# One decoder layer on one core: the sample group's gated recurrence, per head against four heads on four partition groups

### What does this kernel compute?

```python
def hgrn2_recurrence(q, logf, v, s0):
    # S_t = diag(f_t) S_{t-1} + (1 - f_t) i_t^T ; o_t = S_t^T q_t
    # q, logf: (B, T, H, DK); v: (B, T, H, DV); s0: (B, H, DK, DV)
    ...
    def step(S, inp):
        bcum = jnp.cumsum(lf, axis=2)
        blast = bcum[:, :, -1:, :]
        k = -jnp.expm1(lf)
        qe = qb * jnp.exp(bcum)
        ke = k * jnp.exp(-bcum)
        kd = k * jnp.exp(blast - bcum)
        scores = jnp.where(mask, jnp.einsum('bhtk,bhsk->bhts', qe, ke), 0.0)
        o = (jnp.einsum('bhtk,bhkv->bhtv', qe, S)
             + jnp.einsum('bhts,bhsv->bhtv', scores, vb))
        S_new = jnp.exp(blast)[:, :, 0, :, None] * S + jnp.einsum('bhsk,bhsv->bhkv', kd, vb)
        return S_new, o
    ...

oa, s_new = hgrn2_recurrence(silu(qa), logf, ia, s0)
oa = oa * lax.rsqrt(jnp.mean(jnp.square(oa), axis=-1, keepdims=True) + RMS_EPS) * a_gnorm
```

### What was edited?

The sample recurrence handles the heads as two sets of four (u), one head on each group of 32 partitions. For the outputs the states are now the moving side: a product has 32 weight columns (the queries of one head, spread with zeros so that each sequence meets only its own rows) and the state's 128 columns, and four heads write to four partition groups of one bank. Two products with the identity turn the outputs back to the layout of before. The state sums take four heads' 32 rows each from four partition groups, into four of six PSUM banks. ScalarE scales the states in place, with 8 activations per head, and VectorE only adds the sums. Each head has a state buffer of its own, so all loads are issued early; the states are stored from these buffers, the first four behind the last of the late queries. GpSimd clears the spread-query buffer, copies the values onto four partition groups by transfers and lays them out by sequence once per set.

```diff
-    c["seqmask"] = tri & own
+    c["seqmask"] = np.tile(tri & own, (P // CH, 1))
...
-    c["ownseq"] = np.arange(ST)[:, None] // NS == np.arange(NB)[None]
+    c["ownseq"] = np.arange(P)[:, None] % ST // NS == np.arange(NB)[None]
...
-    scmS = place("scmS", [ST, H * ST])
-    smask = place("smask", [ST, CH])
-    ownseq = place("ownseq", [ST, NB])
+    scm4 = place("scm4", [P, 2, ST])
+    smask = place("smask", [P, CH])
+    ownseq = place("ownseq", [P, NB])
     assert cur[0] <= base_c, (cur[0], base_c)
     cur[0] = base_d
     abS, bcS, ebS, keS = (place(k, [P, H * ST]) for k in ("abS", "bcS", "ebS", "keS"))
-    kdS = place("kdS", [ST, H, P])
-    s0 = place("s0", [P, 4, NB, P])
-    vm = place("vm", [ST, 2, NB, P])
-    sn_new = place("sn_new", [P, 4, NB, P])
+    kd4 = abS[:, :].rearrange("p (u k) -> p u k", k=P)
+    v4 = place("v4", [P, 2, P])
+    vm4 = place("vm4", [P, 2, NB, P])
+    s0 = place("s0", [P, H, NB, P])
+    SKEW = ST + NS
+    qm = place("qm", [P, H, NB * SKEW])
+    o4 = bcS[:, :].rearrange("p (u v) -> p u v", v=P)
...
+    q_zero, q_v4, q_qm, q_dec, q_oc, q_ot = (sem(f"q_{k}") for k in ("zero", "v4", "qm", "dec", "oc", "ot"))
+    r_s0 = [sem(f"r_s0{i}") for i in range(H)]
     r_out = [sem(f"r_out{i}") for i in range(4)]
...
-    dss_bank = lambda m: 5 + m % 2
+    dss_bank = lambda m: (0, 1, 5, 6, 2, 3)[m % 6]
+    group4 = lambda i: slice(ST * i, ST * i + ST)
...
             def state_in(h):
-                sp.dma_start(s0[:, h % 4, :, :], dap(a["state_hgrn"], h * P * P, [[P, P], [H * P * P, NB], [1, P]])).then_inc(r_s0[h % 4], 16)
+                sp.dma_start(s0[:, h, :, :], dap(a["state_hgrn"], h * P * P, [[P, P], [H * P * P, NB], [1, P]])).then_inc(r_s0[h], 16)
...
             queries_out(0)
+            for h in range(4, H):
+                state_in(h)
             for d in range(D0 - 2, D0):
                 query_weights(d)
             queries_out(1)
-            for h in range(H):
-                if h in (1, 2):
-                    queries_out(h + 1)
-                sp.wait_ge(q_snew, 2 * (h + 1))
-                sp.dma_start(dap(o["s_sample"], h * P * P, [[P, P], [H * P * P, NB], [1, P]]), sn_new[:, h % 4, :, :]).then_inc(r_out[h % 4], 16)
-                if h + 4 < H:
-                    sp.wait_ge(q_o, h + 1)
-                    state_in(h + 4)
-                if h == 3:
-                    for g in range(2):
-                        sp.wait_ge(r["st"], 4 * (g + 1))
-                        sp.dma_start(dap(carry_d, 512 * g, [[H * P, P], [1, 512]]), r_bufs[g].st[4][:, :, :]).then_inc(r_cst, 16)
+
+            def state_out(h):
+                sp.wait_ge(q_snew, 8 * (h // 4) + 5 + h % 4)
+                sp.dma_start(dap(o["s_sample"], h * P * P, [[P, P], [H * P * P, NB], [1, P]]), s0[:, h, :, :]).then_inc(r_out[h % 4], 16)
+
+            for g in range(2):
+                sp.wait_ge(r["st"], 4 * (g + 1))
+                sp.dma_start(dap(carry_d, 512 * g, [[H * P, P], [1, 512]]), r_bufs[g].st[4][:, :, :]).then_inc(r_cst, 16)
+            queries_out(2)
             for g in range(2):
                 sp.wait_ge(r["mg"], g + 1)
                 for pair in (2 * g, 2 * g + 1):
                     sp.dma_start(dap(mix_d, pair * P * 2 * P, [[2 * P, P], [P, 2], [1, P]]), mg_0[:, 2 * pair:2 * pair + 2, :]).then_inc(r_mix, 16)
+            queries_out(3)
+            for h in range(4):
+                state_out(h)
             sp.wait_ge(q_mg, 1)
             for pair in range(H // 2):
                 sp.dma_start(dap(mix_d, TILES * P * H * P + pair * P * 2 * ST, [[2 * ST, P], [ST, 2], [1, ST]]),
                              mg_S[:, 2 * pair:2 * pair + 2, :]).then_inc(r_mix, 16)
+            for h in range(4, H):
+                state_out(h)
...
         @block.gpsimd
         def _(pool):
+            for i in range(4):
+                pool.dma_start(v4[group4(i), :, :], v_s[0:ST, TILES, :].rearrange("p (u i d) -> p u i d", i=4, d=P)[:, :, i, :]).then_inc(q_v4, 16)
+            nc.gpsimd.memset(qm[:, :, :], 0.0).then_inc(q_zero, 1)
             pool.wait_ge(r_own, 16)
-            for h in range(H):
-                if h >= 2:
-                    pool.wait_ge(q_dss, 2 * (h - 1))
-                nc.gpsimd.tensor_tensor(vm[:, h % 2, :, :], v_s[0:ST, TILES, P * h:P * h + P].unsqueeze(1).to_broadcast([ST, NB, P]),
-                                        ownseq[:, :].unsqueeze(2).to_broadcast([ST, NB, P]), ALU.mult).then_inc(q_vm, 1)
+            pool.wait_ge(q_v4, 64)
+            for u in range(2):
+                nc.gpsimd.tensor_tensor(vm4[:, u, :, :], v4[:, u, :].unsqueeze(1).to_broadcast([P, NB, P]),
+                                        ownseq[:, :].unsqueeze(2).to_broadcast([P, NB, P]), ALU.mult).then_inc(q_vm, 1)
 
...
             act.wait_ge(q_kdp, 1)
-            nc.scalar.activation(kdS[:, :, :], PS[0:ST, 512 * 5:512 * 7].rearrange("p (h k) -> p h k", k=P), ACT.Copy).then_inc(q_kdt, 1)
+            nc.scalar.activation(kd4[:, :, :], bank(5, 2 * P).rearrange("p (u k) -> p u k", k=P), ACT.Copy).then_inc(q_kdt, 1)
             queries(3)
             queries(4)
-            for n in range(2):
-                rec.squares(act, n)
-                queries(5 + n)
-                rec.inverse_root(act, n)
+
+            def decayed(h):
+                for b in range(NB):
+                    at = ST * h + NS * b + NS - 1
+                    last = nc.scalar.activation(s0[:, h, b, :], s0[:, h, b, :], ACT.Copy, scale=ebS[:, at:at + 1])
+                last.then_inc(q_dec, 1)
+
+            act.wait_ge(q_o, 1)
+            for h in range(4):
+                decayed(h)
+            rec.squares(act, 0)
+            queries(5)
+            rec.inverse_root(act, 0)
+            act.wait_ge(q_o, 2)
+            nc.scalar.activation(o4[:, :, :], bank(7, 2 * P, P, 256).rearrange("p (u v) -> p u v", v=P), ACT.Copy).then_inc(q_oc, 1)
+            rec.squares(act, 1)
+            decayed(4)
+            decayed(5)
+            queries(6)
+            rec.inverse_root(act, 1)
+            act.wait_ge(q_ot, 1)
+            nc.scalar.activation(bcS[:, :], bank(7, H * ST), ACT.Square).then_inc(q_sq, 1)
+            decayed(6)
+            decayed(7)
             queries(7)
-            act.wait_ge(q_o, H)
-            nc.scalar.activation(bcS[:, :], bank(7, H * ST), ACT.Square).then_inc(q_sq, 1)
...
             rec.masked(dve, c, 1)
-
-            def sample(h):
-                i = h % 4
-                if h >= 4:
-                    dve.wait_ge(r_out[i], 16)
-                dve.wait_ge(r_s0[i], 16 * (h // 4 + 1))
-                last = by_seq(ebS[:, ST * h:ST * h + ST])[:, :, NS - 1:NS].to_broadcast([P, NB, P])
-                c.step(nc.vector.tensor_tensor(sn_new[:, i, :, :], s0[:, i, :, :], last, ALU.mult))
-                for j in range(2):
-                    dve.wait_ge(q_dss, 2 * h + j + 1)
-                    c.step(nc.vector.tensor_tensor(sn_new[:, i, 4 * j:4 * j + 4, :], sn_new[:, i, 4 * j:4 * j + 4, :],
-                                                   bank(dss_bank(2 * h + j)).rearrange("p (b v) -> p b v", v=P), ALU.add), q_snew)
+            dve.wait_ge(q_zero, 1)
+            by_skew = qm[:, :, :].rearrange("p h (b t) -> p h b t", t=SKEW)
+            c.step(nc.vector.tensor_copy(by_skew[:, :, :, 0:NS], qS.rearrange("p h (b t) -> p h b t", t=NS)), q_qm)
+
+            def sample_sums(n):
+                u, j = n // 2, n % 2
+                for i in range(4):
+                    h, m = 4 * u + i, 4 * n + i
+                    dve.wait_ge(q_dec, h + 1)
+                    dve.wait_ge(q_dss, n + 1)
+                    new = s0[:, h, 4 * j:4 * j + 4, :]
+                    c.step(nc.vector.tensor_tensor(new, new, bank(dss_bank(m)).rearrange("p (b v) -> p b v", v=P), ALU.add), q_snew)
 
             for i in range(4):
                 rec.states(dve, c, 0, i)
-            dve.wait_ge(q_kdp, 1)
-            c.step(nc.vector.tensor_tensor(by_head(scmS[:, :]), by_head(bank(7, H * ST, ST, 256)), smask[:, :].unsqueeze(1).to_broadcast([ST, H, ST]), ALU.mult), q_scm)
+            dve.wait_ge(q_kdt, 1)
+            c.step(nc.vector.tensor_tensor(scm4[:, :, :], bank(5, 2 * ST, P, 256).rearrange("p (u t) -> p u t", t=ST),
+                                           smask[:, :].unsqueeze(1).to_broadcast([P, 2, ST]), ALU.mult), q_scm)
             for i in range(4):
                 rec.states(dve, c, 1, i)
-            for h in range(H):
-                sample(h)
-                if h in (1, 3):
-                    rec.normed(dve, c, h // 2)
+            rec.normed(dve, c, 0)
+            rec.normed(dve, c, 1)
+            sample_sums(0)
+            sample_sums(1)
             dve.wait_ge(q_rstd, 1)
             c.step(nc.vector.tensor_tensor(keS[:, :], keS[:, :], bank(7, H * ST), ALU.mult))
             c.step(nc.vector.tensor_scalar(mg_S[:, :, :], by_head(keS[:, :]), gn[:, 0:1], None, ALU.mult), q_mg)
+            sample_sums(2)
```

(83 more changed lines are left out.)

### What did one profiled run look like?

The page is one execution under the profiler, slowest core; times in us unless marked ns, Lnnn a source line. Parts: engine busy times, 40 slices in busy tenths (PEclk is TensorE's granted clock), DMA queues, the critical chain, the costliest instruction groups (busy, mean ns, idle before and its releaser), DMA issues. The chain is left out here.

```text
span 2487.6 us, 26843 instructions
## 1 busy us (share of the span) xinstructions
PE 1796.7 (72%) x8555; PEld 1027.0 (41%) x8555; DVE 1468.7 (59%) x2994; ACT 656.3 (26%) x1999; POOL 617.7 (25%) x578
## 2 busy tenths in 40 slices
PE   5999989967899677556678637476454558879654
PEld 2878436645555244431336303234110114537311
DVE  1000124337854668899678998469936996353664
ACT  1000011011375433334332325122221123121232
POOL 0000000100222232223342223243423223332342
PEclk8999998668989787855878658778556776575567
DMA  9347616355998899969999887999999999999797
GB/s 321 114 178 279 204 43 182 92 194 172 384 369 307 351 361 391 373 225 386 419 422 413 320 348 280 363 423 421 376 326 415 405 386 395 393 420 382 294 421 294
DMA packets 206926, 798.67 MB, mean 321 GB/s; under 512 B 23929, under 2 KB 88281, under 8 KB 133826
## 3 DMA queue, kind: packets, MB, share of 16 engines
q0 software_dynamic: 81280, 589.48, 59.4%
q1 hardware_dynamic: 115730, 187.04, 21.6%
q10 hardware_dynamic: 9776, 20.43, 2.6%
HBM read 770.47 MB, written 28.63 MB: 321 GB/s over the span
## 5 line engine op out<-in xcount | busy, mean ns | idle before, releaser
L1503 POOL DMA_INDIRECT uv<-in_peer_uv,eidr x512 | 552.4, 1079 | 1341.7 <-PE PS L1537 1110.7
L2029 DVE CUSTOM_DVE_ANT_0 uv<-uv,h2r 128x1024 f32<-128x1024 f32 x544 | 666.9, 1226 | 354.2 <-DMA uv<-in_peer_uv,eidr 279.5
L1537 PE MATMUL PS<-uv,dg 128*32 128x512 f32 x2176 | 470.1, 850 | 440.1 <-ACT dg L1842 417.9
L1537 PEld LDWEIGHTS PS<-uv,dg 128*32 128x32 f32 x2176 | 87.3, 127 | 670.8 <-ACT dg L1842 571.6
L1830 ACT ACTIVATE acts<-dots 128x2 f32<-128x2 f32 x272 | 55.1, 203 | 967.4 <-DVE dots L2029 964.8
L1669 PEld LDWEIGHTS PS<-h2T,wr 128*128 128x128 f32 x1280 | 200.2, 247 | 64.9 <-issue 43.9
L1669 PE MATMUL PS<-h2T,wr 128*128 128x128 f32 (+1 forms) x1280 | 212.3, 332 | 1.7 <-ACT h2T L1958 1.1
L1586 PE MATMUL PS<-htb,wr 128*128 128x416 f32 x384 | 145.9, 535 | 8.3 <-DMA wr<-in_w_late 8.2
L468 PE MATMUL PS<-hT,wb 128*128 128x272 f32 (+1 forms) x608 | 143.8, 399 | 2.8 <-PEq L136 2.8
L1842 ACT ACTIVATE dg<-fold,wts 128x32 f32<-128x32 f32 x544 | 140.9, 305 | 0.0
L468 PEld LDWEIGHTS PS<-hT,wb 128*128 128x128 f32 (+1 forms) x608 | 115.1, 190 | 34.3 <-issue 8.9
(11 more groups left out here) (377 smaller groups left out, 2274.4 us busy)
## 6 DMA issues: line engine op xcount, KB each, us to landing
wr<-in_w_oq SPq DMA_DIRECT2D x120, 512.0 KB, 9.0
wb<-in_w_in SPq DMA_DIRECT2D x15, 2048.0 KB, 10.1
w_ada_p<-in_w_ada POOLq DMA_DIRECT2D x16, 1024.0 KB, 8.0
wr<-in_w_late SPq DMA_DIRECT2D x24, 512.0 KB, 8.5
w_ada_b<-in_w_ada SPq DMA_DIRECT2D x8, 1024.0 KB, 23.5
h2r<-h_d ACTq DMA_DIRECT2D x32, 256.0 KB, 12.1
uv<-in_peer_uv,eidr POOLq DMA_INDIRECT x512, 12.0
kvr<-in_cache_kt SPq DMA_DIRECT2D x48, 128.0 KB, 11.3
```

Source lines behind the costliest of these rows:

```text
L1503: nc.gpsimd.indirect_dma_start(out=uv[j % RING][:, :], out_offset=None, in_=table, in_offset=bass.IndirectOffsetOnAxis(ids, 0)).then_inc(e ...
L1537: mm = nc.tensor.matmul(PS[row:row + ST, at:at + 512], dg[:, j % DR, :], uv[j % RING][:, D + 512 * half:D + 512 * half + 512], start=m == ...
L2029: c.step(nc.vector.tensor_tensor_reduce(out=uv[j % RING][:, 0:D], in0=uv[j % RING][:, 0:D], in1=h2r[:, q // HT % 2, g % 2, :], scale=1.0, ...
```

### How long did it take before?

| | |
|---|---|
| time, median of 3 runs | 2478.44 us (2465.49 to 2482.29) |
| the profiled execution: its own time / its span | 2489.47 us / 2487.6 us |
| mean granted TensorE clock of the span | 0.752 |
| PE / DVE / ACT / POOL busy, whole span | 72% / 59% / 26% / 25% |
| stretch 395 to 412 us: PE busy, granted clock | 17.00 of 17.00 us, 1.00 |
| stretch 425 to 450 us: PE / DVE / ACT busy, granted clock | 25.00 / 6.73 / 2.89 of 25.00 us, 0.73 |
| stretch 475 to 500 us: PE / DVE / ACT busy, granted clock | 24.61 / 9.02 / 0.36 of 25.00 us, 0.50 |
| stretch 500 to 520 us: PE busy, granted clock | 3.84 of 20.00 us, 0.50 |
| stores of the new states: issue to landing, 512 KB each | 3.2 / 3.4 / 4.5 us (min / median / max) |

### What did the forecast say?

The prediction took TensorE's list to bound the stage: 37 us saved there, 11 us given back at the end, net 26 us, so 2478 - 26 = 2452 us, expected between 2436 and 2471.

### What happened to the run time?

Change in run time: -1.4%.

| | before | after |
|---|---|---|
| time, median (all runs beside each other) | 2480.36 us (4 runs, 2465.49 to 2494.48) | 2447.56 us (4 runs, 2443.88 to 2450.22) |
| ratio | | 0.9856, 95% interval 0.9824 to 0.9888 |
| span of the profiled execution | 2487.6 us | 2445.7 us |
| first product of the next stage | 507.38 us | 465.53 us |
| from there to the end of the span | 1980.2 us | 1980.2 us |

The kernel is 1.4% faster, 36 us by the ratio (27.8 to 43.7 us of 2480.36). In the two profiled executions the whole difference, 41.9 us, lies in this stage: the next one starts 41.85 us earlier, and what follows takes 1980.2 us in both.

A forecast was written before the change was run, and what follows sets the result against it.

The forecast's parts named there:

- That TensorE's list is the bound, and VectorE and ScalarE are off the path: Stage from about 380 to 500 us: TensorE has no gap; VectorE's 54.0 us wait is off the path, ScalarE's work hides.
- ScalarE's 64 scalings: State scaling on ScalarE: 0.30 us each, 19 us in all, hidden in 50 us in which it was idle.
- That products on four groups overlap, of output partitions and of input rows alike: Sample recurrence on TensorE: four groups run side by side; outputs 8 us, state sums 6 us, turning back about 1 us.
- count of 68 output products: Sample outputs: 68 new products, or 136 records of 128 columns at 0.037 us, 5 us in all before clock and weight loads.
- What comes behind the last late query: End of the stage: state products, sums, norm steps and a store, about 19 us, giving back 11 us.
- the 37 us saved: TensorE's sample products in this stage: 52.5 us before, 15 us after.
- The sum, 26 us: Whole stage: 37 us saved on TensorE less 11 us given back at the end, passed on whole by a barrier.
- a danger on the slower side: Lower clock in the next stage, one of several terms together giving 2490 us; chance of slower 0.05.

### Why was the prediction right on the sign and too small on the size?

The main cause of the measured gain: TensorE's list bound the stage, and the change took its sample products from 52.5 us to 10.8 us, partly because they run side by side on four groups of the array and partly because the granted clock no longer falls. The same clock made the other products of the list 12.0 us shorter. With output products and state sums both put back, the kernel took 45 us more than the changed one (ratio to the kernel before 1.0038 against 0.9856), which is more than the whole gain of 36 us.

- **That TensorE's list is the bound, and VectorE and ScalarE are off the path: right.** ScalarE's 64 scalings took the 19.0 us expected and held nothing up; VectorE's wait for sums fell from 54.0 us to 3.9. The parts of the change that serve those engines (own buffers, early loads, scaling in place) bring nothing without the new products: with both kinds of products put back, they leave the kernel 9.4 us slower than before (4.2 to 14.9 us). That they are worth nothing beside the new products is not shown: no run had the new products without these parts, and a set of output products takes the states of four heads at once.
- **That products on four groups overlap, of output partitions and of input rows alike: right.** Outputs 4.7 us where 8 was expected, state sums 5.5 where 6 was, the turning back 0.6 where 1 was. Eight records from one group of rows took 3.70 us at full clock and from four groups 1.14. All output products sent to one partition group took 14.3 us instead of 3.9. By line, the saving on these products was 41.7 us, not 37. That the two are near each other is in part luck: 18.7 us of it is low clock, which the prediction had counted as work. Its count of 68 output products was wrong too, there are 72 (64 for the states and 8 for the scores), which changes its 5 us by 0.3.
- **What comes behind the last late query: right in length, wrong in what it takes from the gain.** 19 us was expected, and 20.7 us passed from its end (444.82 us) to the next stage. But these 19 us held three of the four sets of state sums' products (4.5 of the 6 us expected for them), which had already been left out of the 37 us saved; by the prediction's own terms 6.5 us were given back and not 11. Measured, it was 8.0 us: the time from the last product to the next stage grew from 7.8 to 12.1 us, and TensorE waited 3.7 us for VectorE between the last sets.
- **The sum, 26 us: too small, and this is the step that failed.** It took the other products of the list as unchanged. They are the same instructions, but 41.3 us of them became 29.3 us, since the granted clock in the stretches from 412 to 445 us went from 0.62-0.74 to 1.00. The stage became 41.9 us shorter in the profiled pair, 15.9 us beyond the sum. Counted from the end of the fifth late query, TensorE's list became 50.4 us shorter (89.2 to 38.8 us busy) where 37 was expected, most of the surplus being these other products, and 8.0 us were given back where 11 was expected. By the ratio of all runs the gain is 36 us (27.8 to 43.7), so 26 us was below the interval, while the predicted 2452 us was 4 us above the measured 2447.56.
- **The low clock was in the rows and read as a given.** Before, 16 output records took 1.95 us at full clock and 3.58 us at half; four records of sums 1.98 and 3.78 us. At full clock throughout, the sample products of before would have been 8 x (1.95 + 0.30) + 8 x 1.98 = 33.8 us and not 52.5. So of the 53.7 us that the list lost by line, 23 us are work (33.8 to 10.8) and 31 us are clock (18.7 in these products, 12.0 in the others). An estimate that counts no edge twice, from the times at which the groups follow each other at full clock (3.9 us a head, 3.6 for a group of the prompt's outputs, 5.7 for a late query), gives 59 us for the whole list of before instead of 89.2: about 30 of the 50.4 us are clock and 20 are work. The prediction knew the clock only as a danger on the slower side.
- **The clock goes with the work, not with chance or with gaps.** A second profile of each kernel gave the same stretches again (0.74 and 0.57 before, 1.00 and 1.00 after). With the outputs alone in the old form the kernel took 2477.39 us, 29 us more than the changed one by the ratios: the clock fell within the second head's products, and untouched products got longer again (10.6 us instead of 6.0 for those that read the prompt's states). In the new form, but without the overlap, the products of the states cost 14.3 us and the clock stayed at 1.00. So the form of the output products is worth 22 us and their overlap 10 us of stage; the overlap of the state sums is worth 14 us of stage, part of it clock again. By whole runs the two overlaps measure 6.7 and 7.4 us, each with an interval that includes 0; it is the profiles that show them.
- **The old form of the outputs was not the only work in which the clock fell.** In the kernel before it fell first within the prompt's own output products (128 weight columns, 32 moving ones; six records went from 0.76 to 1.33 us), ahead of the sample's output products and state sums, and did so again in the second profile; this fall cost the unchanged products about 3.3 of the 12 us. In the changed kernel these same products kept the full clock, with 2.2 us of the sample's new outputs run just ahead of this part of the list. With the state sums taken from one group of input rows and the new outputs kept, the clock fell within the first set of sums, and the late query behind it took 8.81 us instead of 5.85.

On the clock the Trainium skill, page "TensorE: Matmul & The Clock Gate", section "What's actually happening", says that a gate sets the rate by how busy the engine has been, with 1.2 and 2.4 GHz as its two states. The two levels are seen here (1.95 against 3.58 us for the same records). By that rule an engine with a full queue should stay at the upper level. Taken as the profile counts busy time, the trace differs: at 13.00 of 13.00 us busy the granted clock was 0.50 with the outputs put back and 1.00 in the changed kernel, so here the share of busy time does not tell the two apart.

What stays open: whether the clock goes with the 128 weight columns or with the 4 moving columns of the old form, or with the zeros among the new form's weights; no run changed one of them alone. It is open too whether the first fall, within the prompt's outputs, is gone because the list has another order; no run changed the order alone. And the 9 us that the rest of the change costs without the new products were read from one profile only: 3.3 us behind the last product, 2.6 us of waiting for VectorE and 4.6 us of a longer list, in the profiled pair.

### What carries over to other kernels?

Where TensorE's list binds a stage, read its granted clock stretch by stretch before summing: here, replacing products of 128 weight columns and 4 moving ones also made the unchanged products around them shorter, 41.3 to 29.3 us, together with the new order and the overlap of the state sums. Small products of 32 weight columns or 32 rows belong on different partition groups (four side by side were 3.2 to 3.7 times as fast as one behind another), and it paid to let the wide operand move and the narrow one be the weights (22 us of stage). Work moved to idle engines and buffers of its own brought nothing by themselves while TensorE's list was full, and what moved behind the last product was paid for. When terms are summed, a product that stands in the list must not be counted again in the end of the stage.

### What did the runs show of the hardware?

- The granted clock fell to 0.50 while TensorE was busy without a gap: 13.00 of 13.00 us, in a stretch of products with 128 weight columns and mostly 4 moving ones (the outputs put back). It came back with the late queries of 416 moving columns (0.84 from 435 to 445 us and 1.00 from 465 to 480 us, in the kernel with the outputs put back). It fell as well within products of 128 weight columns and 32 moving ones (before, at about 413 us) and within state sums of 512 moving columns that came from one group of 32 input rows one after another (at about 438 us); with the same sums from four groups it was 1.00 from 435 to 445 us.
- Sixteen records of one shape (128 weight columns, 4 moving) took 1.95 us ahead of the fall and 3.58 us behind it.
- Products on four partition groups overlapped: 64 records of 128 columns took 1.96 us on four groups and 7.17 us on one; eight records of 512 columns took 1.14 us from four groups of input rows and 3.70 us from one.
- The rest of the program, which no kernel here changed, took 1974 to 1986 us from one profile to another, so the start of the next stage told differences of some us better than the whole time did. It is not exact either: the first of the sample's output products began between 407.75 and 410.92 us in the changed kernels, so up to 3 us of such a difference lie ahead of it.
